# Moving pieces of dense products between the waits of TensorE in the delta, linear-attention and latent stages

### What is the reference?

```python
for l in range(DEPTH):
    h = rms_norm(x, pre_mix_g[l])
    z = h @ w_in[l]
    (a_q, a_f, a_i, a_g, b_q, b_k, b_v, b_code, b_g,
     c_q, c_kv, c_kr, d_q, d_k, d_v, d_beta, d_a, d_z) = split_columns(z)
    o_a = hgrn2_mixer(a_q, a_f, a_i, a_g, lower_bounds[l], hgrn_norm_g[l])      # chunk_gla, 4 heads of 64
    o_b = gla_mixer(b_q, b_k, b_v, b_code, b_g, ...)                            # chunk_gla, 4 heads of 32
    o_c = mla_mixer(c_q, c_kv, c_kr, ...)                                       # causal softmax, 4 heads
    o_d = gdn_mixer(d_q, d_k, d_v, d_beta, d_a, d_z, ...)                       # gated delta rule
    mix = jnp.concatenate([o_a, o_b, o_c, o_d], axis=-1) @ w_out[l]
    x = x + rms_norm(mix, post_mix_g[l])
    h = rms_norm(x, pre_ffn_g[l])
    x = x + rms_norm(conv_glu_ffn(h, ...), post_ffn_g[l])

def hgrn2_mixer(q, f_logit, i, g, lb, norm_g):
    ...
    o = chunk_gla(qh, k, i, log_f)
    return rms_norm(o, norm_g) * sigmoid(g)       # the head norm
```

### Which lines change?

- Linear-attention stages: three pieces go ahead of the wait for q; one or two go between the two quads of `decays`; the other places get one piece fewer, and those left over at the end go behind the matmuls of the head norm. ScalarE evicts two products (one product in the first stage) only after the head norm's rstd; in the third of these stages it also evicts two earlier, around `LF_HI`.
- Delta stage: all evictions that were left stood ahead of the head norm's rstd; now one stands there and the others behind it.
- Latent stage: two products go to the start of the stage, two between the rope matmuls; the two that stood ahead of the attention are gone from there, and so the attention has four left of six. Waits on counts of products follow that order (`ahead`, `dense_used`).

No product is added or removed.

```diff
@@ Stream.loads
-    def loads(self, sp, u0, u1, split=None):
+    def loads(self, sp, u0, u1, split=None, ahead=0):
...
-                    sp.wait_ge(self.chip.sem("dense_ready"), self.free_after[i] - u0 + 1)
+                    sp.wait_ge(self.chip.sem("dense_ready"), min(self.free_after[i] + ahead, u1 - 1) - u0 + 1)
@@ delta_stage, scalar
-            meanwhile.scalar(act)
+            meanwhile.scalar(act, 1)
             act.preload_act_table_set(EXP_LN)
             for h in range(2):
                 rstd_of(f"out{h}", RN[h], 64.0)
+            meanwhile.scalar(act)
@@ gla_stage, tensor
-            def decays(half):
+            def decays(half, between):
                 for quad in range(2):
+                    if quad:
+                        meanwhile.tensor(pe, blocks=between)
                     banks = [chip.T.fill(pe), chip.T.fill(pe)]
...
+            meanwhile.tensor(pe, blocks=3)
             pe.wait_ge(chip.sem("q_ready"), 1)
             diagonal(0)
-            meanwhile.tensor(pe, blocks=6)
+            meanwhile.tensor(pe, blocks=4)
             pe.wait_ge(chip.sem("lg_ready"), 1)
...
-            decays(1)
-            meanwhile.tensor(pe, blocks=4)
+            decays(1, 1)
+            meanwhile.tensor(pe, blocks=3)
...
-            decays(0)
-            meanwhile.tensor(pe, blocks=2)
+            decays(0, 2)
+            meanwhile.tensor(pe, blocks=2 if hgrn else 1)
             pe.wait_ge(chip.sem("xl_ready"), 2)
             levels(0, EARLY)
...
-            meanwhile.tensor(pe, blocks=4)
+            meanwhile.tensor(pe, blocks=3 if hgrn else 2)
             pe.wait_ge(chip.sem("xl_ready"), 4)
...
             if nj == 1:
-                meanwhile.tensor(pe, blocks=4)
+                meanwhile.tensor(pe, blocks=3)
...
-                meanwhile.tensor(pe, blocks=2)
+                meanwhile.tensor(pe, blocks=2 if hgrn else 1)
                 pe.wait_ge(chip.sem("cut_ready"), j + 1)
...
-            meanwhile.tensor(pe)
+            meanwhile.tensor(pe, blocks=2 if hgrn else 1)
             for j in range(nj):
                 pe.wait_ge(chip.sem("sq_ready"), j + 1)
                 pe.matmul(chip.T.fill(pe), chip.c("blk64"), SQ[j], start=True, stop=True).then_inc(chip.sem("t_ready"), 1)
+            meanwhile.tensor(pe)
@@ gla_stage, scalar
+            if not hgrn:
+                meanwhile.scalar(act, 1)
             act.activation(LF_HI, chip.T.full(act, LFT), ACT.Copy).then_inc(chip.sem("hi_ready"), 1)
+            if not hgrn:
+                meanwhile.scalar(act, 1)
...
             exponentials(E_LATE, 0)
-            meanwhile.scalar(act)
+            meanwhile.scalar(act, 2 if hgrn else 3)
...
                 act.activation(R[j], R[j], ACT.Exp, scale=-0.5).then_inc(chip.sem("rstd_ready"), 1)
+            meanwhile.scalar(act)
@@ latent_stage
-            stream.loads(sp, uq, u1)
+            stream.loads(sp, uq, u1, ahead=2)
...
         def _(pe):
+            meanwhile.tensor(pe, 2)
             for i in range(3):
...
             for i, x in enumerate(QH + KH[0:1]):
                 pe.wait_ge(chip.sem("rope_ready"), i + 1)
                 pe.matmul(chip.V.fill(pe)[0:96, :], chip.c("ropem")[0:96, 0:96], x[0:96, :], ...)
-            meanwhile.tensor(pe, 2)
+                if i in (1, 3):
+                    meanwhile.tensor(pe, 1)
...
                 act.activation(SQ[i], x, ACT.Square).then_inc(chip.sem("sq_ready"), 1)
+            meanwhile.scalar(act, 2)
             rstd(chip, act, a, R[0], chip.T.take(act), 256.0, chip.sem("rstd_ready"))
...
-                pool.wait_ge(chip.sem("dense_used"), 10 + k + 1)
+                pool.wait_ge(chip.sem("dense_used"), (10 if k >= 2 else 0) + k + 1)
...
-            vec.wait_ge(chip.sem("dense_used"), 10)
+            vec.wait_ge(chip.sem("dense_used"), 12)
             v.tell(chip.sem("tab_ready"))
```

### Where does the old version spend its time?

How to read it: one execution, slowest core, us unless ns; L and a number is a source line. 1 busy time by engine, 2 the same in 40 slices (tenths; PEclk the granted TensorE clock), 3 DMA queues, 4 the chain that set the end, 5 groups by cost and what they waited for, 6 DMA issues and landing times. The chain is left out here.

```text
span 2587.3 us, 35637 instructions
## 1 busy us (share of the span) xinstructions
PE 2338.3 (90%) x14396; PEld 1590.2 (61%) x14396; DVE 1119.4 (43%) x2014; ACT 997.6 (39%) x1789; POOL 21.0 (1%) x20
## 2 busy tenths in 40 slices
PE   6998788899999989888888999997989978999898
PEld 4664343378888666444444888884866636886455
DVE  4532334555552364232255555424327644423344
ACT  4412324444442342222334444423345554324463
POOL 0000001000000000000010000000000000000000
PEclk8999988999999999998899999998999969999799
DMA  4011100022222121110001222222221102222000
GB/s 175 34 35 50 50 18 33 33 98 86 94 98 98 65 68 34 34 50 33 34 33 49 98 98 85 94 82 88 83 81 50 34 17 82 79 70 97 1 1 33
DMA packets 23783, 159.84 MB, mean 62 GB/s; under 512 B 2881, under 2 KB 3521, under 8 KB 4801
## 3 DMA queue, kind: packets, MB, share of 16 engines
q1 hardware_dynamic: 23616, 157.53, 17.5%
HBM read 155.43 MB, written 2.10 MB: 61 GB/s over the span
## 5 line engine op out<-in xcount | busy, mean ns | idle before, releaser
L652 DVE TENSOR_TENSOR arena_r<-ring,arena_r 128x512 fp32r<-128x512 f32 x424 | 290.4, 692 | 556.5 <-ACT arena_r L643 556.1
L643 ACT ACTIVATE arena_r<-ring 128x512 fp32r<-128x512 f32 x424 | 264.6, 631 | 610.9 <-PE banks L698 569.2
L696 PE MATMUL banks<-oT_r,arena_r 128*128 128x512 f32 x1008 | 408.0, 405 | 26.8 <-DVE hT_r L683 17.3
L698 PE MATMUL banks<-oT_r,arena_r 128*128 128x512 f32 x1008 | 401.7, 399 | 0.0
L697 PE MATMUL banks<-hT_r,arena_r 128*128 128x512 f32 x928 | 371.2, 400 | 0.0
L722 PE MATMUL banks<-hT,ring 128*128 128x512 f32 (+1 forms) x576 | 285.1, 631 | 20.9 <-DVE hT L863 20.9
L696 PE MATMUL banks<-arena_r,arena_r 128*128 128x512 f32 x592 | 243.5, 411 | 21.6 <-DVE arena_r L683 10.7
L696 PEld LDWEIGHTS banks<-oT_r,arena_r 128*128 128x128 f32 x1008 | 190.8, 189 | 81.2 <-DVE hT_r L683 37.2
L697 PE MATMUL banks<-arena_r,arena_r 128*128 128x512 f32 x608 | 239.2, 393 | 0.0
L698 PE MATMUL banks<-arena_r,arena_r 128*128 128x512 f32 x592 | 233.9, 395 | 0.0
L698 PEld LDWEIGHTS banks<-oT_r,arena_r 128*128 128x128 f32 x1008 | 191.4, 190 | 46.5
(11 more groups left out here) (375 smaller groups left out, 3017.9 us busy)
## 6 DMA issues: line engine op xcount, KB each, us to landing
ring<-weights SPq DMA_DIRECT2D x142, 1024.0 KB, 4.9
xT<-x_features SPq DMA_DIRECT2D x2, 1024.0 KB, 6.2
arena<-memory SPq DMA_DIRECT2D x2, 1024.0 KB, 5.0
y_features<-xT SPq DMA_DIRECT2D x8, 256.0 KB, 2.0
const<-constants SPq DMA_DIRECT2D x1, 1088.0 KB, 8.4
const<-constants SPq DMA_DIRECT2D x1, 512.0 KB, 9.2
arena<-positions SPq DMA_DIRECT2D x1, 256.0 KB, 5.4
small<-late_vectors SPq DMA_DIRECT2D x1, 151.5 KB, 5.6
```

The source lines that it names most:

```text
L643: act.activation(hi, self.stream.block(b, n), ACT.Copy).then_inc(self.chip.sem("hi_ready"), 1)
L652: vec.tensor_tensor(lo[:, 0:n * P], self.stream.block(b, n), hi[:, 0:n * P].bitcast(F32), ALU.subtract).then_inc(self.chip.sem("lo_ready"), 1)
L696: pe.matmul(out, w_hi, hi, start=k == 0, stop=False)
L698: ins = pe.matmul(out, w_lo, hi, start=False, stop=k == nk - 1)
```

### How fast was the old version?

| | |
|---|---|
| time, median of 3 runs | 2589.95 us (2586.68 to 2591.05) |
| profiled execution | 2589.47 us, span 2587.3 us |
| TensorE busy | 2338.3 us, 90% of the span |
| VectorE busy | 1119.4 us, 43% |
| ScalarE busy | 997.6 us, 39% |
| GpSimd busy | 21.0 us, 1% |
| granted TensorE clock, mean | 0.942 |
| DMA | 159.84 MB, mean 62 GB/s |

### What happened to the run time?

The edit saved 3.3% of the run time.

The changed kernel took 2503.72 us (median of 4 runs, 2500.29 to 2505.36), the kernel before, in the same runs, 2590.5 us. The ratio is 0.9665 with a 95% interval of 0.9653 to 0.9676: 86.8 us less. The forecast was 2540 us, in a range of 2520 to 2563 us.

What follows compares the result with a forecast made beforehand. The prediction took TensorE to set the time in the stages that change. From 2590.5 us, 50 us of filled waits and 12 us from the clock, less 12 us of new waits, gave 2540 us, range 2520 to 2563 us.

Steps and rivals of the forecast that it cites:

- 50 us filled: Delta, linear-attention and latent stages: total of TensorE's waits that the moved pieces and evictions would remove, 50 us.
- the clock: Stretches just after TensorE's waits, a few in each layer: running them at full speed gives back an estimated 12 us.
- the ends of the stages: Stage changes and rope waits: 6 of 11.7 us behind delta, 6 of 10.0 ahead of the latent norm, 6 elsewhere.
- TensorE's wait for q: Linear-attention stages: three pieces cover the whole wait, 7.4 us over both layers.
- Between the quads of the decays: Linear-attention stages: one or two pieces there cover most of the 15.0 us of waiting, say 12.
- the head norm's wait: Head norm's matmul: with the Square ahead of the evictions on ScalarE, about 6 of 8.0 us go.
- the waits for a free dense bank: Four waits of TensorE, 6.5 us, vanish because ScalarE evicts products earlier.
- new waits: Attention with four pieces of six, the latent norm's rstd, and uncovered waits for VectorE: 12 us charged against the gain.
- The strongest way to the other side: Changed stages: VectorE's and ScalarE's chains set their length, plus extra table loads; about 2597 us; slower by over 0.2%: 0.03.

### Why was the prediction wrong: right waits, half the price?

**The main cause.** TensorE sets the time of the delta and linear-attention stages, and the change fills its waits there with pieces of dense products that are due anyway (a piece is one 128x128 weight block times 512 tokens). That pays twice: the waits go, and without them TensorE's granted clock stays full, so that the same matmuls take less time. Over the whole span the waits fell by 52.3 us (243.6 to 191.3) and TensorE's busy time by 33.7 us (2338.3 to 2304.6), for the same 14396 matmuls; the span fell by 86.2 us. The measured time fell from 2590.5 to 2503.72 us, ratio 0.9665 (0.9653 to 0.9676). The forecast was 2540 us: 38 us from waits (50 us filled, 12 us new) and 12 us from the clock. The waits gave 14.3 us more than that, the busy time 21.7 us more.

**The step that failed most: the clock.** The prediction saw that four pieces took 5.23 us after a wait where 3.6 us is usual, but put back only 12 us for "a few such stretches". The busy time fell by 33.7 us. In the three linear-attention stages of the first layer the granted clock rose from 0.91, 0.92 and 0.83 to 1.00, which of TensorE's two levels, 1.2 and 2.4 GHz, means all of the time at the upper one, and their busy time fell by 3.5, 2.2 and 9.0 us. Another 4.2 us fell in the latent stage, where it is not shown that this shortens anything. One stretch had been read where the clock of the whole stage was to be had.

That this is a cause of its own is shown by a kernel that moved no useful work: the kernel before with unread matmuls in TensorE's waits took 2567.21 us, ratio 0.9904 (0.9885 to 0.9923), 23.1 us less. Its stages beside the other two, first layer, in us, each from ScalarE's first instruction behind the change of stage:

| stage | before | unread matmuls in the waits | after |
|---|---|---|---|
| delta | 124.06 | 124.06 | 119.95 |
| linear attention 1 | 53.09 | 50.01 | 42.61 |
| linear attention 2 | 61.32 | 59.13 | 49.97 |
| linear attention 3 | 69.48 | 61.79 | 52.02 |
| latent | 79.17 | 78.37 | 77.25 |
| sum | 387.12 | 373.36 | 341.80 |

Of the 45.3 us of the first layer, 13.8 come with the clock alone (10.3 of 45.5 in the second); the rest needs the waits themselves filled with work. The clock of the third linear-attention stage was 0.97 there and not 1.00, so the clock's full price may be higher. A first kernel of this kind, with fewer unread matmuls, gained only 7.8 us: the third linear-attention stage still ran at 0.86. The Trainium skill ("TensorE: Matmul & The Clock Gate", Part 1: The HAM clock gate) says that the throttled state is the default and that activity releases it. This case agrees: unread activity was enough to release it.

**The second step that failed: the ends of the stages.** The prediction took 6 of TensorE's 11.7 us of waiting behind the delta stage, 6 of 10.0 us ahead of the latent stage's norm, and 6 us for the other stage changes and the waits for the rope, 18 us. These waits shrank by 9.8, 8.0 and 13.5 us, 31.3 us. What is left at a stage change is about 1 us (0.94 to 1.43 us in the first layer), since the head norm's rstd and last multiply now run wholly under dense pieces. Of the 8.0 us, 3.8 are due to the two products at the start of the latent stage: with that stage alone put back, the wait was 5.8 us. With the stage ends of the change alone the kernel took 2551.42 us, 39.2 us less; with everything but them 2549.28 us, 41.3 us less. Neither half is the main one.

**What was right.** TensorE's wait for q went from 7.4 us to nothing, as said. Between the quads of the decays 13.8 of 15.0 us went (12 were said), of the head norm's wait all 8.0 us (6 were said), and of the waits for a free dense bank all 6.5 us. The prediction named the reason for the head norm's wait rightly: ScalarE evicted every product ahead of the Square.

**What was set against it.** The prediction charged 12 us for new waits; they came to 14.6 us, so the size was right, in part by luck, as nearly all of it stands in one place: ahead of the latent stage's attention TensorE now waits 14.3 us for VectorE, 7.1 us in each layer, where it waited 0.9 us. The attention itself, with four dense products instead of six, has no longer waits than before, though the prediction named it first. The new wait does not lengthen the stage, which went from 79.17 to 77.25 us: the trace suggests that up to that point VectorE's chain through the rope sets its pace. With the latent stage alone put back, the changed kernel took 2502.55 us (2498.33 to 2508.36), no different from 2503.72 us, although its trace has the stage at 80.88 us. So what the latent stage's own waits are worth in the sum, between nothing and 7.7 us over both layers, stays open.

**The strongest way to the other side** was that VectorE's and ScalarE's chains set the length of these stages, with 2597 us. It may hold for the latent stage, where it is argued from the trace. In the linear-attention stages of the changed kernel TensorE's waits for VectorE are 0.6 us in all and those for ScalarE 5.9 us, over both layers.

### What carries over to other kernels?

Price a wait of TensorE by the stage's granted clock as well as by its own length: busy time in the stage, times the share by which the clock is below 1.00, is what comes back on top once the waits are filled (0.17 of 58.72 us is 10.0 us in the third linear-attention stage, and 9.0 us came; in the first two it is 4.0 us each, and 3.5 and 2.2 us came). Put filler work at a stage's end behind the last small matmul, and its eviction behind the last step of the critical chain, so that the change of stage finds every engine done. And ask of each stage who sets its length before pricing its waits: what TensorE's waits and clock in the latent stage were worth, the times could not show.

### What did the runs show of the hardware that was not expected?

A low clock followed not only long waits but also short ones in close succession, though not each time. In the third linear-attention stage before, the clock was 0.68 from 324.01 to 335.92 us, behind a wait of 4.47 us, and 1.00 from there to 341.60 us. Then, with waits of 1.26, 1.63, 0.78, 1.22 and 1.62 us between 338.4 and 352.9 us, it was 0.81 from 341.60 to 352.80 us and 0.63 from there to 365.65 us. With unread matmuls in these waits it was 1.00 from 335 to 380 us of that kernel's trace. In the first stage before, waits of 1.26, 0.78 and 1.24 us were followed by 3.8 us at 0.55 (232.20 to 236.00 us); in the second, waits of 1.26, 0.78 and 1.23 us were followed by 11 us at 1.00 (286.02 to 297.20 us).

GpSimd's additions now run while VectorE works on the rope, and hold it up. The changed kernel's timeline of GpSimd in the latent stage of the first layer:

```profile
375.85 1.39 POOL L1938 TENSOR_TENSOR hT<-hT,arena 128x512 f32<-128x512 f32 x1 [18.99 <-ACT arena L738]
379.22 1.26 POOL L1938 TENSOR_TENSOR hT<-hT,arena 128x512 f32<-128x512 f32 x1 [1.99 <-ACT arena L738]
```

And that of VectorE:

```profile
375.42 0.69 DVE L1952 TENSOR_TENSOR arena<-arena,const 96x512 f32<-96x512 f32 x1
376.14 1.64 DVE L1953 TENSOR_TENSOR arena<-arena 96x512 f32<-96x512 f32 x1
377.82 0.69 DVE L1951 TENSOR_TENSOR arena<-banks,const 96x512 f32<-96x512 f32 x1
378.54 0.69 DVE L1952 TENSOR_TENSOR arena<-arena,const 96x512 f32<-96x512 f32 x1
379.26 1.77 DVE L1953 TENSOR_TENSOR arena<-arena 96x512 f32<-96x512 f32 x1
```

The two additions of VectorE that begin just after one of GpSimd took 1.64 and 1.77 us instead of 0.69 us, 2.0 us more in the chain that TensorE then waits for. The whole chain grew by 1.1 us only, from 13.1 to 14.2 us, as the three copies at its end took 2.28 us before, with one of GpSimd's additions beside them, and 1.32 us now. The Trainium skill ("SBUF — State Buffer", SBUF: two separate sides) says that a VectorE operation with two SBUF inputs and a GpSimd operation that reads SBUF contend for a shared pair of ports, which one of them holds for a whole instruction; the trace agrees in that the VectorE operation ends about 0.5 us after GpSimd's (377.78 after 377.24, and 381.03 after 380.48). With the latent stage alone put back, GpSimd's additions still met the rope, and two of VectorE's took 1.15 and 1.69 us. No run moved the additions alone.
